# Second modulation split over three stages, loads across a barrier, and half a gate projection moved into the key units

### Which function is being tuned?

```python
c_act = silu(c); cc_act = silu(c_ctx)
sh1, sc1, g1, sh2, sc2, g2 = split(c_act @ w_ada + b_ada, 6)      # c_act: 2048, w_ada: 2048 x 12288
h  = rmsnorm(x, norm1_g) * (1 + sc1) + sh1                       # 512 latent tokens
hc = rmsnorm(ctx, norm1_g) * (1 + csc1) + csh1                   # 256 context tokens
q, f_fwd, f_bwd, i, g, dq, dk, dv = split(h @ w_in, 8)           # each 1024 wide; the same for hc
hg = readout(scan_fwd + scan_bwd, g)                             # readout ends with * silu(g)
da = softmax(q1 k1) v - lam * softmax(q2 k2) v                   # rotary positions on dq, dk
x  = x + g1 * (concat(hg, da) @ w_out)
x  = x + g2 * peer(rmsnorm(x, norm2_g) * (1 + sc2) + sh2)        # 16384 experts, top 16 of 8 heads
```

### What does the change do?

The second modulation's eight groups go six, one and one to the gates, keys and weighted sums (before: five, three and none). Some loads of the gate stage are issued inside the opening, into places of its stage buffers that are no longer used. A step of the opening waits for its normalised tokens tile by tile, and one step moves behind the last modulation row. In the key stage the first eight gate lights are worked off in steps 18 to 23, the rotated keys start one step later, and the own tokens are added by GpSimd later.

```diff
-def quarter_of_unit(nc, pe, k, n, q):
+def quarter_of_unit(nc, pe, k, n, q, ready=None):
...
     for kt in kts:
         w = slice(kt % 8 * P, (kt % 8 + 1) * P)
+        if ready is not None:
+            pe.wait_ge(ready, 2 * kt + 2)
...
+WIDE_GATES = Wide(0, 6, (2, 2, 2, 2, 2, 2, 2, 2, 0, 0))
-WIDE_GATES = Wide(0, 5, (2, 2, 2, 2, 2, 2, 1, 1, 1, 1, 0, 0))
...
-STEPS_AT = {8 * q + 13 + u: (q, u) for q in range(3) for u in range(2)}
+STEPS_AT = {13: (0, 0), 14: (0, 1), 21: (1, 0), 22: (1, 1), 29: (2, 1)}
...
+            sp.wait_ge(z["mod_used"], 30)
+            for d, name in ((MIN, "floor_min"), (MAJ, "floor_maj")):
+                sp.dma_start(k.floor[d][:], dram[name].to_broadcast([P, NEAR])).then_inc(k.floor_in, 16)
+            for l in range(LIGHT_STAGES):
+                load_light(sp, k, dram, l)
+            for i in range(len(k.st)):
+                WIDE_GATES.load(sp, dram, None, k.st, k.st_in, k.bias, k.bias_in, i)
...
             def step(q, u):
-                pe.wait_ge(z["h_lo"], 8 * q + 8)
-                quarter_of_unit(nc, pe, k, u, q)
+                quarter_of_unit(nc, pe, k, u, q, ready=z["h_lo"])
...
             turn_row(MOD1_CHUNKS - 1)
+            step(2, 0)
             step(3, 0)
             step(3, 1)
...
-ROTATED_AT = {2: 0, 4: 1, 6: 2, 9: 3, 13: 4, 17: 5, 21: 6, 24: 7}
+ROTATED_AT = {3: 0, 5: 1, 7: 2, 10: 3, 13: 4, 17: 5, 21: 6, 24: 7}
-GATE_LIGHTS_AT = {23: range(0, 2), 24: range(2, 7), 25: range(7, 12), 26: range(12, GATE_LIGHTS)}
+GATE_LIGHTS_AT = {18: (0,), 19: (1,), 20: (2,), 22: (3,), 23: (4, 5, 6, 7), 24: (8, 9, 10), 25: (11, 12, 13), 26: (14, 15)}
-WIDE_KEYS = Wide(WIDE_GATES.groups, 3, (3, 3, 3, 3, 2, 2, 0, 0))
+WIDE_KEYS = Wide(WIDE_GATES.groups, 1, (0, 0, 2, 2, 2) + (1,) * 10 + (0, 0))
-        lights = [k.raw[s] for s in SPARE] + st
+        lights = st + [k.raw[s] for s in SPARE]
...
+                if b == 17:
+                    sp.wait_ge(z["acc"], 17 * wide.groups)
+                    for l in range(len(st)):
+                        load_gate_light(l)
+                if b == KEY_STEPS - 4:
+                    for l in range(len(lights), len(lights) + len(st)):
+                        load_gate_light(l)
                 if b == KEY_STEPS - 3:
                     sp.wait_ge(kz["used"], len(HALVES) - 2)
-                    for l in range(len(SPARE)):
+                    for l in range(len(st), len(lights)):
                         load_gate_light(l)
-            sp.wait_ge(z["acc"], 17 * wide.groups)
-            for l in range(len(SPARE), GATE_LIGHTS):
-                if l >= len(lights):
-                    sp.wait_ge(z["l_used"], l - len(lights) + 1)
+            for l in range(len(lights) + len(st), 2 * len(lights)):
                 load_gate_light(l)
-                if l == len(lights) + 2:
-                    sp.wait_ge(z["own"], 1)
-                    sp.wait_ge(kz["used"], len(HALVES))
-                    for kt in range(TURNED_STAGES):
-                        load_turned(sp, k, dram, kt)
+            sp.wait_ge(z["own"], 1)
+            sp.wait_ge(kz["used"], len(HALVES))
+            for kt in range(TURNED_STAGES):
+                load_turned(sp, k, dram, kt)
+            for l in range(2 * len(lights), GATE_LIGHTS):
+                load_gate_light(l)
...
-            g.tensor_tensor(own[:], k.h_hi[:, :, 0:OWN].bitcast(F32), k.h_lo[:, :, 0:OWN].bitcast(F32), ALU.add).then_inc(z["own"], 1)
...
                 g.tensor_tensor(rot[:], rot[:], rtmp[:], ALU.add).then_inc(z["kr"], 1)
+                if h == 2:
+                    g.tensor_tensor(own[:], k.h_hi[:, :, 0:OWN].bitcast(F32), k.h_lo[:, :, 0:OWN].bitcast(F32), ALU.add).then_inc(z["own"], 1)
...
+WIDE_SUMS = Wide(WIDE_KEYS.first + WIDE_KEYS.groups, 1, (2,) * 8 + (0, 0))
+LATE = 12
...
+            load_wide(0)
+            load_wide(1)
             sent = 0
             for i in range(SLOTS):
+                load_wide(i + 2)
+                if i + TURNED_STAGES == LATE:
+                    sp.wait_ge(z["acc"], 17)
                 if i + TURNED_STAGES < KT:
                     load_turned(sp, k, dram, i + TURNED_STAGES)
                 if VALUE_STAGES <= i + 2 < SLOTS:
...
+                for n in wide.at(i):
+                    wide.product(nc, dve, k, z, st, s_a, wacc, bias, z["bias_in"], n)
...
             for i in range(SLOTS):
                 weighted(i)
+                for j, half in wide.summed_at(i):
+                    mod2_sum(j, half)
```

More of the change, by code:

```diff
@@ L211, in store, with load_light @@
         nc.scalar.activation(mrow[:], bank[0:1, :], ACT.Copy).then_inc(read, 1)
+WIDE_GATES = Wide(0, 6, (2, 2, 2, 2, 2, 2, 2, 2, 0, 0))
 MOD1_CHUNKS = ADA1 // 4
 STAGES = 6
-STEPS_AT = {8 * q + 13 + u: (q, u) for q in range(3) for u in range(2)}
+LIGHT_STAGES = 2
+def load_light(sp, k, dram, l):
+    if l >= LIGHT_STAGES:
+        sp.wait_ge(k.light_used, l - LIGHT_STAGES + 1)
+    sp.dma_start(k.light[l % LIGHT_STAGES][:], dram["w_light"][l // 8, :, l % 8 * LIGHT:(l % 8 + 1) * LIGHT]).then_inc(k.light_in[l % LIGHT_STAGES], 16)
+STEPS_AT = {13: (0, 0), 14: (0, 1), 21: (1, 0), 22: (1, 1), 29: (2, 1)}
 def opening(nc, k, dram):
@@ L226, in opening @@
         kz = k.z
-        stage = [sb(f"ada_stage{s}", [P, UNIT]) for s in range(STAGES)]
+        assert nc.sbuf_base == k.stage_place
+        places = [sb(f"ada_stage{s}", [P, UNIT]) for s in range(STAGES)]
+        stage = [places[(s - 2) % STAGES] for s in range(STAGES)]
         square = [sb(f"squares{s}", [P, TOK]) for s in range(2)]
@@ L428, in _ @@
             turn_row(MOD1_CHUNKS - 1)
+            step(2, 0)
             step(3, 0)
             step(3, 1)
+EARLY_WIDTH = 3 * UNIT + WIDE + 2 * NEAR
 GATE_STEPS = 4 * (GATE_UNITS - OPENING_UNITS)
 QUERY_GROUPS = 4
-LIGHT_STAGES = 2
 LIGHTS_AT = [2] * 4 + [1, 0] * (8 * (QUERY_GROUPS - 1))
@@ L457, in gates_and_weights @@
         kz, wide = k.z, WIDE_GATES
+        assert nc.sbuf_base == k.stage_place
+        early = sb("loaded_early", [P, EARLY_WIDTH])
+        st, bias, light, floor = k.st, k.bias, k.light, k.floor
         whole, turned = sb("whole_tokens", [P, TOK]), sb("turned_tokens", [P, TOK])
-        own, light = sb("h_own", [P, KT, OWN]), [sb(f"light{s}", [P, LIGHT]) for s in range(LIGHT_STAGES)]
+        own = sb("h_own", [P, KT, OWN])
         row, sig, raw_part = sb("own_rows", [P, 512]), sb("part_sigmoid", [P, 4 * OWN]), sb("part_raw", [P, 4 * OWN])
         dup = sb("twice_identity1", [P, OWN])
-        st, acc, bias, mrow = [sb(f"ada2_{s}", [P, WIDE]) for s in range(4)], sb("mod2_acc", [P, WIDE]), sb("mod2_bias", [1, WIDE]), sb("mod2_row", [1, 512])
+        acc, mrow = sb("mod2_acc", [P, WIDE]), sb("mod2_row", [1, 512])
         query = sb("hg_query", [P, HEADS, OWN])
-        f_min, floor = sb("f_min", [P, MINT]), [sb(f"floor{d}", [P, NEAR]) for d in range(2)]
+        f_min = sb("f_min", [P, MINT])
         f = (f_min, k.keep)
@@ L473, in gates_and_weights @@
         V = S[:, 0:(LEVELS + 1) * OWN]
-        names = ("const_in floor_in whole turn turned turned_out own row l_used fold t_read silu sig f1 f2 lf zero near cum eb kx qx qi key kd x ex diag ab far far_read lv pr col "
-                 "acc mod_sum mod_row mod_stored bias_in share_out")
+        names = ("const_in whole turn turned turned_out own row fold t_read silu sig f1 f2 lf zero near cum eb kx qx qi key kd x ex diag ab far far_read lv pr col "
+                 "acc mod_sum mod_row mod_stored share_out")
         z = {n: sem("p2_" + n) for n in names.split()}
-        s_l, s_a = ([sem(f"p2_{n}{s}") for s in range(w)] for n, w in (("light_in", LIGHT_STAGES), ("ada2_in", len(st))))
+        s_l, s_a = k.light_in, k.st_in
         block = ctx.enter_context(nc.Block())
@@ L484, in _ @@
         def _(sp):
[L485 to L488, removed]
             def load_wide(b):
                 for i in wide.at(b):
-                    wide.load(sp, dram, z, st, s_a, bias, z["bias_in"], i)
+                    if i >= len(st):
+                        wide.load(sp, dram, z, st, s_a, bias, k.bias_in, i)
             def store_share(h):
@@ L496, in store_share @@
                 sp.dma_start(dram["at"][h], share[:]).then_inc(z["share_out"], 16)
[L498 to L501, removed]
             for dst, src in ((dup, dram["twice_identity"][:, 0:OWN]), (masks, dram["level_masks"])):
@@ L512, in _ @@
                     if l + LIGHT_STAGES < 8 * QUERY_GROUPS:
-                        load_light(l + LIGHT_STAGES)
+                        load_light(sp, k, dram, l + LIGHT_STAGES)
                 load_wide(b + 2)
@@ L640, in own_rows @@
             def own_rows(g):
-                act.wait_ge(z["l_used"], 8 * g + 8)
+                act.wait_ge(k.light_used, 8 * g + 8)
                 if g:
@@ L759, in active_part @@
                 v.tensor_tensor(query[:, 4 * g:4 * g + 4].rearrange("p h n -> p (h n)"), raw_part[:], sig[:], ALU.mult).then_inc(z["silu"], 1)
-            dve.wait_ge(z["floor_in"], 32)
```

(73 more changed lines are left out.)

### What did one profiled run look like?

One profiled execution on the slowest core, in us unless ns is written; L12 is line 12 of the kernel. 1 busy time (PEld: TensorE's weight loads), 2 busy tenths in 40 slices (PEclk: granted clock), 3 DMA queues, 4 the chain that ended last, 5 costly groups with the idle time before them and its releaser, 6 DMA issues. The chain is left out here.

```text
span 1439.9 us, 14231 instructions; the slowest of 8 cores (1420.5 to 1439.9 us)
## 1 busy us (share of the span) xinstructions
PE 872.4 (61%) x4506; PEld 598.0 (42%) x4506; DVE 773.4 (54%) x1013; ACT 299.4 (21%) x482; POOL 442.1 (31%) x414
## 2 busy tenths in 40 slices
PE   0578579988998888798869999997410000000005
PEld 0135446766676767585627888723100000000001
DVE  4243248566755862755622300023398897777776
ACT  4221415434442441221123321112000000000001
POOL 0000143345323531210100000000447687676750
PEclk9677789999999999898989999988755555555555
DMA  8998387867788534765767459399999999999994
GB/s 269 325 341 280 91 259 238 273 226 217 231 253 259 169 116 142 248 212 183 240 201 236 146 181 314 123 322 348 330 340 347 330 343 331 344 344 330 344 334 160
DMA packets 82297, 371.44 MB, mean 258 GB/s; under 512 B 10264, under 2 KB 17240, under 8 KB 56688
## 3 DMA queue, kind: packets, MB, share of 16 engines
q1 hardware_dynamic: 60304, 228.41, 49.1%
q0 software_dynamic: 18432, 134.23, 27.3%
q10 hardware_dynamic: 3488, 7.90, 1.4%
HBM read 360.51 MB, written 9.99 MB: 257 GB/s over the span
## 5 line engine op out<-in xcount | busy, mean ns | idle before, releaser
L1495 POOL DMA_INDIRECT ring<-in_u,expert x64 | 117.4, 1835 | 347.6 <-PE p_rows L1566 282.1
L1615 PE MATMUL p_rows<-x_own,twice_identity 64*64 64x512 f32 x8 | 7.8, 1081 | 355.6 <-DVE h L1747 355.6
L142 PE MATMUL p_unit<-h_hi,unit_high 128*128 128x512 f32 x384 | 171.4, 446 | 11.2 <-DVE h_lo L369 6.1
L1712 DVE SCALAR_TENSOR_TENSOR mod_scale<-ring,h 128x2048 f32<-128x2048 f32 x64 | 146.7, 2292 | 34.4 <-DMA ring<-in_u,expert 29.6
L143 PE MATMUL p_unit<-h_lo,unit_high 128*128 128x512 f32 x384 | 157.7, 411 | 0.0
L144 PE MATMUL p_unit<-h_hi,unit_low 128*128 128x512 f32 x384 | 157.0, 409 | 0.0
L1495 POOL DMA_INDIRECT ring<-in_v,expert x64 | 139.2, 2174 | 57.0 <-DVE mod_gate L1747 18.3
L1615 PEld LDWEIGHTS p_rows<-x_own,twice_identity 64*64 64x64 f32 x8 | 1.1, 202 | 361.1 <-issue 361.1
L199 DVE SCALAR_TENSOR_TENSOR mod_acc<-ada,c_act,mod_acc 128x1024 f32<-128x1024 f32 x75 | 108.9, 1452 | 23.0 <-DMA ada<-in_w_ada 19.8
L121 DVE TENSOR_TENSOR unit_low<-unit_raw,unit_high 128x1024 fp32r<-128x1024 f32 x48 | 62.4, 1301 | 95.7 <-ACT unit_high L113 95.6
L142 PEld LDWEIGHTS p_unit<-h_hi,unit_high 128*128 128x128 f32 x384 | 78.1, 203 | 66.9 <-issue 52.5
(11 more groups left out here) (308 smaller groups left out, 1745.1 us busy)
## 6 DMA issues: line engine op xcount, KB each, us to landing
ada<-in_w_ada SPq DMA_DIRECT2D x80, 512.0 KB, 7.8
ada_stage<-in_w_ada SPq DMA_DIRECT2D x32, 1024.0 KB, 16.5
unit_raw<-in_w_head SPq DMA_DIRECT2D x48, 512.0 KB, 8.0
light<-in_w_light SPq DMA_DIRECT2D x32, 512.0 KB, 6.8
value_weights<-in_w_iv SPq DMA_DIRECT2D x32, 512.0 KB, 5.5
ring<-in_w_out SPq DMA_DIRECT2D x16, 1024.0 KB, 11.5
ring<-in_w_query SPq DMA_DIRECT2D x16, 1024.0 KB, 31.8
ada_0b<-in_w_ada SPq DMA_DIRECT2D x16, 512.0 KB, 4.9
```

Source lines behind the costliest of these rows:

```text
L142: mm(dst, hi[:, w], tok(k.h_hi, kt), start=kt == 0, stop=False)
L1495: nc.gpsimd.indirect_dma_start(ring[row_place(n)][:], None, dram[table], bass.IndirectOffsetOnAxis(expert[:, pick:pick + 1], 0)).then_inc( ...
L1712: v.scalar_tensor_tensor(products[:], ring[row_place(pick)][:], 1.0, h2[:], ALU.mult, ALU.mult, accum_out=pre[:, pick:pick + 1]).then_inc( ...
```

### What were the times without the change?

| what | value |
|---|---|
| median of 3 runs | 1447.75 us (1444.82 to 1449.76) |
| profiled execution, its own time | 1441.8 us |
| span of its slowest core | 1439.9 us (all cores: 1420.5 to 1439.9) |
| mean granted clock of the cores | 0.792 to 0.800 of full speed |
| TensorE matmul busy | 872.4 us (61%) |
| VectorE busy | 773.4 us (54%) |
| ScalarE, GpSimd busy | 299.4 us (21%), 442.1 us (31%) |
| HBM over the span | 257 GB/s; the highest of the 40 slices 348 |
| from issue to landing, median | `ada` 7.8 us, `light` 6.8 us, `value_weights` 5.5 us (512 KB each) |

### What was expected?

Up to about 935 us TensorE was taken to set the end, so its waits were counted: -5 - 9 + 3 - 12 - 8 + 9 = -22, giving 1426, and 1428 us after a lower clock; range 1413 to 1442.

### What happened to the run time?

Run time went down by 1.2%.

The changed kernel takes 1428.98 us (median of seven executions), the kernel before beside it 1447.53 us: 18.6 us less, ratio 0.988 (95% interval 0.985 to 0.991). The page's execution has a span of 1423.7 us on its slowest core, core 6.

The account below looks back on a forecast made before the run.

Parts of the forecast that it names:

- The step on waits in the keys: Key stage: with 16 wide products for 48 and later rope, most of 16.6 us (`rope_key`) and 3.5 us (`mod_acc_b`) goes: -12.
- The step on the clock: Whole kernel: a denser TensorE runs at a lower granted clock, giving back some gain, 1426 to 1428 us.
- The step on the tail: Key stage's tail: the 10.5 us wait should go, but lights 10 to 15 and turned tokens still need loading: -8.
- The weighted sums: Weighted sums: eight slots of some 4.3 us each get 1 MB more, 440 GB/s against 348; filled buffers absorb part: +9.
- The gates: Gate stage: loads ahead of the barrier cut light waits, -9; six modulation groups instead of five add sum waits, +3.
- The opening: Opening's last quarter: a step moved into the 6.1 us wait for `h_lo`, with waits tile by tile, saves time: -5.
- The strongest way to a slower time: Blocked synchronous queue delays turned tokens: weighted sums +20, gate sums +15, half the gains kept, 1466 us; slower 0.07.

### Why the time came out as predicted, and which steps did not

The prediction of 1428 us (1413 to 1442) met 1429 us. That it is so close is luck: large errors cancelled. The key stage gained 17 us more than forecast and the opening 3 us more, while the weighted sums and the gates came out 12 us worse each.

**The main cause of the gain is the key stage: 199.4 to 162.4 us.** Of these 37 us, 33.4 come from taking two of its three wide groups away: the kernel before with only that edit has a key stage of 166.0 us and a whole time of 0.978 of before (the edit also changes the rhythm of the group that stays). The later rope steps and the later own tokens together account for at most 1.0 us (165.0 us in the changed kernel with the lights put back), the moved lights for 2.6 us. "Group" here and below is one of the eight parts of the second modulation, 16 weight tiles of 512 KB each, which VectorE multiplies beside the matmuls.

**The step on waits in the keys failed in size: -12 became -33.** It read 20 us of waits that hang on the wide groups (16.6 for `rope_key`, the rotated keys, and 3.5 for the modulation's accumulator), took 12 of them away and put no price on what a wait does to the clock. With only the two groups taken away the stage lost 34.6 us on core 5: 23.3 of idle time, nearly all the waits and some smaller ones, and 11.3 of busy time, as the matmuls ran at a granted clock of 0.95 instead of 0.90. Behind the waits stands VectorE's program order: the product for the rotation stands behind three wide products in each step, and those wait for their tiles. With a sixteenth of the bytes and all products kept, the stage took 181.5 us, so the loads were 18 us of it; the other 15 us stayed with the products, which the run did not take apart further.

**The step on the clock failed in its reason.** It gave 2 us back for a denser TensorE at a lower clock. The rows that it was made from say the opposite: 0.98 where TensorE was busy 92.4 of 93 us, 0.93 where it was busy 56.0 of 60. In the key stage TensorE became denser (idle 36.5 to 7.7 us) and its granted clock rose from 0.90 to 0.96, which saved 9.0 us of busy time on nearly the same work. In the gates and the weighted sums the clock fell (0.93 to 0.90, 0.99 to 0.96) and busy time grew by 8.7 and 8.3 us. Over all four stages it grew by 3.2 us, near the 2 us of the forecast, but by luck: it was given back where TensorE waited more, not where it was denser. The table has it inside the stages. In five-microsecond windows of the key stage on core 5, first of the kernel before, then of the changed kernel (length, busy time of TensorE, its weight loads, VectorE, ScalarE and GpSimd, then granted clock, share of the DMA engines, GB/s):

```profile
573.00:578.00 5.00, 3.98 (x18) 2.87 (x17) 3.83 (x11) 1.21 (x2) 1.33 (x1) 1.00 1.00 343
578.00:583.00 5.00, 1.46 (x13) 1.26 (x11) 3.59 (x4) 0.87 (x2) 0.00 (x0) 0.85 0.44 176
583.00:588.00 5.00, 1.19 (x2) 0.70 (x3) 4.13 (x5) 0.00 (x0) 1.26 (x1) 0.50 0.98 315
588.00:593.00 5.00, 5.00 (x15) 3.61 (x14) 3.44 (x4) 1.01 (x3) 2.05 (x1) 0.63 0.95 288
593.00:598.00 5.00, 5.00 (x33) 4.27 (x33) 4.60 (x6) 1.42 (x2) 0.00 (x0) 1.00 0.64 178
```

```profile
575.00:580.00 5.00, 5.00 (x28) 4.01 (x27) 3.28 (x4) 1.94 (x3) 2.06 (x1) 1.00 0.65 213
580.00:585.00 5.00, 5.00 (x26) 3.98 (x26) 3.54 (x5) 0.99 (x2) 1.37 (x2) 1.00 0.88 309
585.00:590.00 5.00, 5.00 (x34) 4.26 (x33) 3.88 (x6) 1.51 (x2) 0.20 (x1) 1.00 0.51 155
```

**The step on the tail was right locally and wrong in sum.** The step expected -8 from gate lights (weight blocks for the gate projection) moved ahead in the key stage. The 10.5 us wait for `hg_gate_rows` did go, and the part of the stage behind the first load of the turned tokens got 6.7 us shorter (29.3 to 22.6). But the steps ahead of it grew by 3.1 us through the lights moved there. Over the cores the stage was 165.0 us with the lights put back and 162.4 with them moved, so that -8 became -2.6, and the whole kernel's time did not tell the two apart (ratio to before 0.989 and 0.988).

**The weighted sums were mis-sized: +9 became +21.3.** The step set 1.9 MB for each of eight slots of 4.3 us (440 GB/s) against 348 GB/s, the highest rate of a slice of the page. That the loads would go beyond what arrives was right. With the eighth group left out the stage took 175.8 us, as before the change; with its bytes cut to a sixteenth and all else kept, 180.2 us. So 17 us go with the bytes, and 4 us with the products, the sums and the order in SyncE's program. What was mis-sized is the rate: 15 MB at 348 GB/s take 9 us more than eight such slots, with nothing absorbed by buffers; but over the 65 us from 717 to 782 us the loads came at 284 GB/s, with the DMA engines busy 0.86 of the time, while SyncE stood 40.7 us in all before places that VectorE had not freed (27.4 us with the thin loads). The slots are longer, too: in the kernel before two token tiles come every 10.3 us, 5.1 us each. Buffers filled ahead did not help at the start: the first wide tile was queued behind values and shares, and VectorE stood 14.3 us before it. The changed kernel's timeline of VectorE, core 5, between two tiles of the tokens:

```profile
718.69 0.96 DVE L904 TENSOR_TENSOR turned_parts<-turned_raw,turned_parts 128x768 fp32r<-128x768 f32 x1 [9.80 <-ACT turned_parts L898]
733.94 0.75 DVE L199 TENSOR_SCALAR mod_acc_c<-ada_0c,c_act 128x1024 f32<-128x1024 f32 x1 [14.29 <-DMA ada_0c<-in_w_ada]
735.89 1.28 DVE L202 SCALAR_TENSOR_TENSOR mod_acc_c<-ada_1c,c_act,mod_acc_c 128x1024 f32<-128x1024 f32 x1 [1.19 <-DMA ada_1c<-in_w_ada]
737.09 0.95 DVE L904 TENSOR_TENSOR turned_parts<-turned_raw,turned_parts 128x768 fp32r<-128x768 f32 x1
```

The low part of the next token tile, at 737.1, stands behind the wide tiles in VectorE's program; TensorE waits 3.7 us for it and then restarts at the lower clock: its next matmuls follow each other every 0.43 us, and every 0.23 us from 741.8 us on.

**The gates were wrong in sign: -6 became +6.** The change put six groups there instead of five. The profiled execution shows +6.2; the same six-group stage in two other kernels (the lights put back; the eighth group left out) was 1.6 and 3.5 us longer than the 391.8 us of before, so +2 to +6. Both terms that the step named were about right. For the lights loaded over the barrier it had -9: their waits fell from 15.1 to 5.1 us (median of the cores). For the sums of the modulation it had +3: their waits rose from 15.4 to 17.5 us, and to 20.5 and 20.6 in the two other kernels. What it put at nothing is what else the sixth group costs: the wait for `whole_tokens`, token tiles that GpSimd adds up from two parts, rose from 10.3 to 15.1 us and more, and TensorE's busy time from 340.4 to 342.5, 344.9 and 347.0 us. With five groups and the rest of the change kept, the stage took 380.1 us, where the stage of before took 395.5 on the same chip; so a sixth group costs 13 to 18 us, not 3. That run changed the rhythm with the number, so it does not part the two. GpSimd's short operations for the levels became slower beside the busier VectorE: L581 below is the changed kernel with six groups (core 5), then with five (core 2). The means of this line lie between 565 and 610 ns in seven core traces with six groups, between 401 and 446 ns in eight with five; the three lines like it rose less (on core 2 from 361 to 457, 317 to 339 and 315 to 357 ns).

```profile
L581 POOL TENSOR_TENSOR levels<-cum_own 128x32 f32<-128x32 f32 x48 | 27.1, 565 | 0.0
```

```profile
L581 POOL TENSOR_TENSOR levels<-cum_own 128x32 f32<-128x32 f32 x48 | 20.3, 423 | 0.0
```

The Trainium skill, "SBUF — State Buffer", section "SBUF: two separate sides", calls the port pair that VectorE and GpSimd share "an exclusive lock, not a bandwidth split" and counts VectorE operations with two SBUF inputs, as the wide product is, among those that take it against a GpSimd operation that reads SBUF, as these do. The means of 565 and 423 ns fit that; no run here took VectorE's part away to prove it, and that the slower GpSimd operations are what TensorE's longer waits for `whole_tokens` come from is not shown either.

**The opening: -5 became -8.1.** The wait of 6.1 us for `h_lo`, the low part of the normalised tokens, is gone: the step moved behind the last modulation unit fills it, and that unit's last product starts at 140.2 us instead of 144.8 on core 5. Other waits grew a little, so that idle time fell by 3.8 us there. The rest, which the step did not count, is busy time: 95.9 to 91.1 us on as many matmuls, at a granted clock of 0.82 instead of 0.79. No run took the opening's parts apart, so this rests on the two traces.

The strongest way to a slower time was SyncE, blocked by wide loads behind VectorE, delaying the tokens of the weighted sums. Its size did occur, 21 us there, close to the 20 it was given, but not by that path in the main: the order of loads, products and sums had 4 us left once the bytes were cut. The whole came out faster because the key stage gained more than it was given, not half.

### What carries over to other kernels?

A background computation costs what it delays in the program of the engine that carries it: ask which operation stands behind it in that engine's order and who waits for that one, and not only for the wait that bears its name. When waits of the matrix engine go, count their length and the slow restart behind each; when new ones arise, count both too. Before more loads go into a stage, set the bytes of its busiest stretch against a rate that was held over a whole stretch (284 GB/s here) and not against the best slice of the page (348), and look where the first of the new loads stands in the queue. And read a wait on all cores before you say that it did or did not change: here one core showed 16.0 us where the median of the cores was 17.5 and another had 23.9.

### What did the runs show of the hardware?

- The granted clock followed idle time, with all eight cores at work: 0.99 over the weighted sums before, where TensorE idled 2.9 us in 175.7, and 0.50 and 0.63 in the two five-microsecond windows at and behind a wait of 7.4 us in the keys.
- Nearly the same matmuls of the key stage took 163.3 us of busy time with 36.5 us of idle time (799 matmuls) and 154.3 us with 7.7 us (791).
- One line of GpSimd's operations on 128x32 values (L581 of the changed kernel, L561 before) took 401 to 446 ns on average beside five groups on VectorE in the gate stage and 565 to 610 ns beside six.
- In the changed kernel loads ran at 284 GB/s on average over the first 65 us of the weighted sums (18.4 MB, DMA engines busy 0.86 of the time, core 5), where the best slice of the page of before reaches 348, and five-microsecond windows with a busy share of 0.98 or more had 294 to 346: the peak of a slice is no rate to plan a stage by.
